# A gated linear attention head whose root is taken in two parts, with the first output turn inside the last gate projection

**Profiler page.** The page is one execution under the profiler, slowest core; times in us unless marked ns, Lnnn a source line. Parts: engine busy times, 40 slices in busy tenths (PEclk is TensorE's granted clock), DMA queues, the critical chain, the costliest instruction groups (busy, mean ns, idle before and its releaser), DMA issues.

```text
span 2471.6 us, 32993 instructions
## 1 busy us (share of the span) xinstructions
PE 2280.5 (92%) x11992; PEld 1902.0 (77%) x11992; DVE 1617.7 (65%) x1407; ACT 1274.8 (52%) x1268; POOL 513.6 (21%) x427
## 2 busy tenths in 40 slices
PE   6799999978999999996899899999969999999991
PEld 3688787867788878885899788888857788888870
DVE  4332424278888888886632465555678888888885
ACT  4432322256777777775422211111367787777762
POOL 1100000002323333331100222123112333322311
PEclk8899999988999999998899999999989999999995
DMA  4302110138999999998432322121179999999985
GB/s 151 105 18 62 45 51 11 37 120 307 359 374 375 374 365 365 379 373 311 133 137 84 93 73 72 55 76 56 55 253 363 365 379 376 379 369 373 365 296 208
DMA packets 135960, 539.94 MB, mean 218 GB/s; under 512 B 29440, under 2 KB 62208, under 8 KB 85216
## 3 DMA queue, kind: packets, MB, share of 16 engines
q1 hardware_dynamic: 101792, 449.11, 49.4%
q0 software_dynamic: 34112, 90.07, 10.2%
HBM read 516.03 MB, written 56.62 MB: 232 GB/s over the span
## 4 chain that ended last, share of the span: by engine, by line
PE 61%; DMA 16%; DVE 10%; ACT 7%; issue 5%; POOL 0%; POOLq 0%; DVEq 0%; ACTq 0%; SPq 0%
DMA raw<-in_moe_w_dram 14%; PE ps_pj L461 13%; PE ps_pj L463 12%; PE ps_pj L462 12%; PE ps_tr L461 6%; PE ps_tr L463 5%; PE ps_tr L462 5%; DVE w_lo L435 5%; ACT w_hi L429 4%; PE ps_tr L1604 1%; PE ps_aux L1239 1%; PE ps_tr L986 1%; PE ps_aux L979 1%; DVE x_sb L1916 1%; DVE xt_lo L1651 1%
## 5 line engine op out<-in xcount | busy, mean ns | idle before, releaser
L435 DVE TENSOR_TENSOR w_lo<-raw,w_hi 128x2048 fp32r<-128x2048 f32 x424 | 973.1, 2298 | 277.4 <-ACT w_hi L429 272.8
L429 ACT ACTIVATE w_hi<-raw 128x2048 fp32r<-128x2048 f32 x424 | 812.1, 1916 | 359.0 <-DMA raw<-in_moe_w_dram 174.3
L461 PE MATMUL ps_pj<-w_hi,xt_hi 128*128 128x512 f32 x1024 | 411.1, 401 | 5.0 <-DVE xt_lo L1651 4.7
L463 PE MATMUL ps_pj<-w_hi,xt_lo 128*128 128x512 f32 x1024 | 405.8, 396 | 0.0
L462 PE MATMUL ps_pj<-w_lo,xt_hi 128*128 128x512 f32 x1024 | 404.9, 395 | 0.0
L461 PE MATMUL ps_pj<-w_hi,ht_hi 128*128 128x256 f32 x1024 | 294.0, 287 | 2.3 <-ACT v_out L1264 2.3
L463 PE MATMUL ps_pj<-w_hi,ht_lo 128*128 128x256 f32 x1024 | 289.2, 282 | 0.0
L462 PE MATMUL ps_pj<-w_lo,ht_hi 128*128 128x256 f32 x1024 | 289.1, 282 | 0.0
L461 PEld LDWEIGHTS ps_pj<-w_hi,xt_hi 128*128 128x128 f32 x1024 | 194.6, 190 | 49.0 <-DVE xt_lo L1651 5.5
L463 PEld LDWEIGHTS ps_pj<-w_hi,xt_lo 128*128 128x128 f32 x1024 | 193.3, 189 | 45.4
L462 PEld LDWEIGHTS ps_pj<-w_lo,xt_hi 128*128 128x128 f32 x1024 | 193.9, 189 | 42.9
(11 more groups left out here) (271 smaller groups left out, 3288.9 us busy)
## 6 DMA issues: line engine op xcount, KB each, us to landing
raw<-in_moe_w_dram SPq DMA_DIRECT2D x384, 1024.0 KB
raw<-in_sgu_w_in_dram SPq DMA_DIRECT2D x16, 1024.0 KB
raw<-in_gla_w_in_dram SPq DMA_DIRECT2D x8, 1024.0 KB
h_rows<-raw POOLq DMA_DIRECT2D x16, 512.0 KB, 2.9
half<-y_rows POOLq DMA_DIRECT2D x16, 512.0 KB, 4.5
v_rows<-v_out POOLq DMA_DIRECT2D x8, 1024.0 KB, 4.6
raw<-in_sgu_w_out_dram SPq DMA_DIRECT2D x8, 1024.0 KB
v_s<-v_rows POOLq DMA_DIRECT2D x8, 1024.0 KB, 5.6
```

The source lines that it names most:

```text
L429: act.activation(m.w_hi[b % ring][:], m.raw[:, b % RAW, :], ACT.Copy).then_inc(st.hi, 1)
L435: dve.tensor_tensor(m.w_lo[b % ring][:], m.raw[:, b % RAW, :], m.w_hi[b % ring][:].bitcast(F32), ALU.subtract).then_inc(st.split, 1)
L461: pe.matmul(out, hi_l, hi_r, start=first, stop=False)
L463: return pe.matmul(out, lo_l, hi_r, start=False, stop=last)
```

**Old kernel.**

| What | Value |
| --- | --- |
| median of 3 runs | 2469.16 us (2467.87 to 2473.16) |
| the profiled execution | 2473.31 us, its span 2471.6 us |
| busy PE, DVE, ACT, POOL | 92%, 65%, 52%, 21% of the span |
| mean granted TensorE clock | 0.963 |
| the root of a head (ACT, L1061), 4 times | 0.30 us each, at 167.4 to 494.8 us |
| its table load, and that of the last SiLU | 1.28 us each |
| the reciprocal (DVE, L1114), 4 times | 0.20 us each |
| one gated tile (DVE, L1117), 32 times | 0.48 us each |
| VectorE idle ahead of the reciprocal | 12.6 us in 4 times |

**Computes.**

```python
def step(state, inp):
    q_, k_, v_, g_ = inp
    b = jnp.cumsum(g_, axis=2)
    b_end = b[:, :, -1:, :]
    k_dec = k_ * jnp.exp(b_end - b)
    att = jnp.einsum('bhtk,bhsk->bhts', q_, k_dec)
    o = (jnp.einsum('bhtk,bhkv->bhtv', q_ * jnp.exp(b_end), state)
         + jnp.einsum('bhts,bhsv->bhtv', att, v_))
    new_state = (jnp.exp(b_end)[:, :, 0, :, None] * state
                 + jnp.einsum('bhsk,bhsv->bhkv', k_dec, v_))
    return new_state, o
...
o = rmsnorm(o, head_g).reshape(B, S, GLA_HV)
o = o * jax.nn.silu(r.astype(jnp.float32))
return o.astype(h.dtype) @ w_out
```

**Patch.** The root of a head is taken for tiles 0 to 6 after the square of tile 6 and for tile 7 later, each with a reciprocal of its own. The turn of tile 0 (of tiles 0 and 1 in the last head) is put in the middle of the last gate projection, after four of its eight column blocks. Its high part is taken ahead of the second root and the last SiLU. VectorE scales the last gate and takes the second reciprocal ahead of tile 4 (in the last head after the first pair's low part and the router's split). The count of one semaphore per head goes from 2 to 3.

```diff
--- before.py
+++ after.py
@@ -796,11 +796,13 @@
     pe.wait_ge(s.n_lo, n * TILES + (g + 1) * TILES // 2 + 2)
 
 
-def project(pe, s, n, out, stationary, moving):
+def project(pe, s, n, out, stationary, moving, between=None):
 
 
     group_free(pe, s, n)
     for c in range(DC):
+        if c == DC // 2 and between is not None:
+            between()
         last = three(pe, out, stationary(c, 0), stationary(c, 1), moving(c, 0), moving(c, 1), c == 0, c == DC - 1)
     last.then_inc(s.pj_full, 1)
 
@@ -949,10 +951,10 @@
         ht = [m.ht_hi, m.ht_lo]
         first = h * HEAD_GROUPS
 
-        def rows(n, t, slot):
+        def rows(n, t, slot, between=None):
             project(pe, s, first + n, m.pj[t % 2][:, 0:DV],
                     lambda c, part: ht[part][:, c, t * P:(t + 1) * P],
-                    lambda c, part: w[part][slot][:, c * SLICE:(c + 1) * SLICE])
+                    lambda c, part: w[part][slot][:, c * SLICE:(c + 1) * SLICE], between)
 
         wait_split(pe, s.w, h * 4 + GLA_AT)
         for g in range(4):
@@ -987,8 +989,6 @@
                           m.q_t[:, c * CHUNK:(c + 1) * CHUNK], m.state[:, c % 2, :],
                           start=True, stop=True).then_inc(s.o_mm, 1)
 
-        rows(12 + TILES - 1, TILES - 1, 0)
-
         def turn(t):
             pe.wait_ge(s.og, h * TILES + t + 1 + TILES)
             pe.wait_ge(s.ot_lo, h * TILES + t + 1)
@@ -1006,12 +1006,9 @@
                     last = pe.transpose(m.ps[0][:, (2 * k + c) * P:(2 * k + c + 1) * P], o[:, c, :], m.ident[:])
             last.then_inc(s.ot_tr, 2)
 
+        rows(12 + TILES - 1, TILES - 1, 0, lambda: turn_pair(0) if last_head else turn(0))
         wait_split(pe, s.w, h * 4 + GLA_AT + 3)
         ot = [m.ot_hi, m.ot_lo]
-        if last_head:
-            turn_pair(0)
-        else:
-            turn(0)
         for t in range(TILES):
             if t + 1 < TILES and not last_head:
                 turn(t + 1)
@@ -1050,6 +1047,10 @@
             act.wait_ge(s.og, h * TILES + t + 1)
             act.activation(m.rg[:, t, :], m.pj[t % 2][:, 0:DV], ACT.Silu).then_inc(s.pj_act, 1)
 
+        def root(a, b):
+            act.wait_ge(s.o_evac, h * TILES + b + 2)
+            act.activation(m.ostd[:, a:b], m.oss[:, a:b], ACT.Sqrt, scale=1.0 / DV, bias=m.eps[:, 0:1]).then_inc(s.o_std, 1)
+
         for t in range(TILES):
             if t < TILES - 1:
                 gate(t)
@@ -1057,24 +1058,32 @@
             act.activation(m.o[:, t, :], m.tr[t % 2][:, 0:DV], ACT.Copy)
             act.wait_ge(s.o_evac, h * TILES + t + 2)
             act.activation(m.tr[t % 2][:, BANK:BANK + DV], m.tr[t % 2][:, 0:DV], ACT.Square, accum_out=m.oss[:, t:t + 1]).then_inc(s.o_evac, 1)
-        act.wait_ge(s.o_evac, h * TILES + TILES + 2)
-        act.activation(m.ostd[:], m.oss[:], ACT.Sqrt, scale=1.0 / DV, bias=m.eps[:, 0:1]).then_inc(s.o_std, 1)
+            if t == TILES - 2:
+                root(0, TILES - 1)
+
+        def pair_hi(t):
+            act.wait_ge(s.ot_tr, h * TILES + t + 2)
+            act.activation(m.ot_hi[:, t:t + 2, :], m.ps[0].rearrange("p (t v) -> p t v", t=2),
+                           ACT.Copy).then_inc(s.ot_hi, 2)
+
+        def turned_hi(t):
+            act.wait_ge(s.ot_tr, h * TILES + t + 1)
+            act.activation(m.ot_hi[:, t, :], m.ps[t % 2][:, 0:DV], ACT.Copy).then_inc(s.ot_hi, 1)
+
+        if last:
+            pair_hi(0)
+        else:
+            turned_hi(0)
+        root(TILES - 1, TILES)
         gate(TILES - 1)
         if last:
-            def pair_hi(t):
-                act.wait_ge(s.ot_tr, h * TILES + t + 2)
-                act.activation(m.ot_hi[:, t:t + 2, :], m.ps[0].rearrange("p (t v) -> p t v", t=2),
-                               ACT.Copy).then_inc(s.ot_hi, 2)
-
-            pair_hi(0)
             for t in range(TILES):
                 if t % 2 == 0 and t + 2 < TILES:
                     pair_hi(t + 2)
                 leave_act_step(act, m, s, 0, t, HEADS)
         else:
-            for t in range(TILES):
-                act.wait_ge(s.ot_tr, h * TILES + t + 1)
-                act.activation(m.ot_hi[:, t, :], m.ps[t % 2][:, 0:DV], ACT.Copy).then_inc(s.ot_hi, 1)
+            for t in range(1, TILES):
+                turned_hi(t)
                 if t == TILES // 2:
                     split_hi(act, m, s.w, 4, raw_count(h, 4, 4))
             split_hi(act, m, s.w, 5, raw_count(h, 4, 5), (s.y_full, h * TILES + TILES))
@@ -1092,7 +1101,7 @@
         split_lo(dve, m, s.w, 2, h * 4 + GLA_AT + 2)
         dve.wait_ge(s.k_tr, h + 1)
         dve.tensor_tensor(m.kd[:], m.tr[0][:].rearrange("p (t k) -> p t k", t=TILES), m.dec[:], ALU.mult).then_inc(s.kd, 1)
-        dve.wait_ge(s.head_step, h * 2 + 1)
+        dve.wait_ge(s.head_step, h * 3 + 1)
         def gate_gain(t):
             dve.wait_ge(s.pj_act, h * HEAD_GROUPS + 12 + t + 1 + 2)
             dve.tensor_tensor(m.rg[:, t, :], m.rg[:, t, :], m.head_g[:], ALU.mult).then_inc(s.rgh, 1)
@@ -1110,9 +1119,18 @@
                 split_lo(dve, m, s.w, 3, h * 4 + GLA_AT + 3)
             if c % 2 == 1 and c < CHUNKS - 1:
                 gate_gain(c // 2)
-        dve.wait_ge(s.o_std, h + 1)
-        dve.reciprocal(m.orstd[:], m.ostd[:]).then_inc(s.head_step, 1)
-        dve.wait_ge(s.head_step, h * 2 + 2)
+        def inverse(k, a, b):
+            dve.wait_ge(s.o_std, h * 2 + k + 1)
+            dve.reciprocal(m.orstd[:, a:b], m.ostd[:, a:b]).then_inc(s.head_step, 1)
+            dve.wait_ge(s.head_step, h * 3 + k + 2)
+
+        def last_gate():
+            gate_gain(TILES - 1)
+            inverse(1, TILES - 1, TILES)
+            dve.wait_ge(s.rgh, h * TILES + TILES)
+
+        inverse(0, 0, TILES - 1)
+        dve.wait_ge(s.rgh, h * TILES + TILES - 1)
         def gated(t):
             dve.scalar_tensor_tensor(m.o[:, t, :], m.o[:, t, :], m.orstd[:, t:t + 1], m.rg[:, t, :],
                                      ALU.mult, ALU.mult).then_inc(s.og, 1)
@@ -1123,13 +1141,11 @@
                               m.ot_hi[:, t:t + 2, :].bitcast(F32), ALU.subtract).then_inc(s.ot_lo, 2)
 
         if last:
-            dve.wait_ge(s.rgh, h * TILES + TILES - 1)
             for t in range(4):
                 gated(t)
-            gate_gain(TILES - 1)
-            dve.wait_ge(s.rgh, h * TILES + TILES)
             pair_lo(0)
             router_split(dve, m, s, 0, step)
+            last_gate()
             def gated_pair(t):
                 gated(t)
                 gated(t + 1)
@@ -1142,10 +1158,9 @@
             leave_dve_end(dve, m, s, 0, step)
             return
         for t in range(TILES + 2):
-            if t == 1:
-                gate_gain(TILES - 1)
+            if t == TILES // 2:
+                last_gate()
             if t < TILES:
-                dve.wait_ge(s.rgh, h * TILES + (TILES - 1 if t < TILES - 1 else TILES))
                 gated(t)
             if 1 <= t <= TILES:
                 dve.wait_ge(s.ot_hi, h * TILES + t)
```

**Estimate beforehand.** TensorE was taken to set the pace, with one hole per head. Filling holes, 7.5 us, plus restored clock, 6.6 us, summed to 14.1 us, to 2455; predicted 2455.5 us, range 2450 to 2462.

**Outcome.** The edit saved 0.56% of the run time.

The changed kernel takes 2461.97 us, median of 12 runs (2454.54 to 2465.79), beside 2474.54 us for the kernel before in its 12 runs (2467.87 to 2485.1). The ratio is 0.9944, 95% interval 0.9928 to 0.9961, so 13.9 us less than before (9.7 to 17.8). Of the nine runs of the kernel with the filled hole (under the experiments), one took 2612.12 us at a granted clock of 0.827, and the ratio given there leaves it out.

The account below looks back on a forecast made before the run.

Parts of the forecast that it names:

- a clock that still falls: Behind the heads' former holes: if TensorE's granted clock drops despite the change, the kernel takes about 2461.5 us.
- The chain through the root: Last gate projection: early seven-tile root gives the first gated tile at 166.35, before the projection's middle at 166.7; no turn stall.
- the other side: Inside the last projection: the turn waits behind the new table load, the hole splits in two, the clock falls; 2471 us.
- The hole: Between last gate projection and first output product: gain 1.8 us in each of three heads, 2.1 in the last, 7.5 us.
- The clock: Output products behind each hole: without the hole the clock should not fall from full to half; 6.6 us come back.
- Nothing later hides it: Stages after the holes: the gain is kept, since head weights are loaded long ahead at a DMA share under 0.1.

**Why the prediction was right.**

**The main cause.** The first output turn now stands in the middle of the last gate projection, and a root over seven of the eight tiles has its input ready there in time. The gain comes from the ends of the four heads, where TensorE stood idle between the last gate projection and the first output product. From the start of the last gate matmul to the start of the first output product it was 2.59 us in the first head and is 0.28 us. The traces show the four ends 14.5 us shorter (109.12 to 105.51 us for a head, three times, and 3.69 us in the last), and the measured ratio of 0.9944 (0.9928 to 0.9961) is 13.9 us. Of the 14.5 us, about 8.5 us are the hole itself and 6.0 us are TensorE's clock, which fell to half speed behind the hole (granted clock 0.51 and 0.50) and no longer does (1.00).

**The amount.** 2455.5 us was forecast from a before of 2469.16 us, a gain of 13.7 us; the sum in the text was 14.1 us. Measured were 2461.97 us, at the upper edge of the range 2450 to 2462, because the kernel before itself took 2474.54 us in the runs beside it; against that it is 12.6 us by medians and 13.9 us by the ratio. That the median lies within the range, by 0.03 us, is luck. It also lies next to the 2461.5 us that the prediction gave for a clock that still falls, so the time alone doesn't tell the two forecasts apart; the granted clock of 1.00 behind the former holes does.

**The chain through the root.** Forecast: an early root over seven tiles has the first gated tile ready before the middle of the last projection, so the turn doesn't stall. So it was: the root starts at 165.44 us, the middle is reached at 167.2 us, and the turn follows the matmul ahead of it by 0.12 us and the projection goes on 0.16 us later, without a wait. Even the last head, for which 0.2 us of stall were allowed, had none (the matmul ahead starts at 483.60 us, the turn at 483.72 us, the next matmul at 484.12 us). With the root of seven tiles moved back behind tile 7 TensorE waited 1.71 us in the middle of the projection and the gain at the heads fell from 14.5 to 6.1 us. That stall was what the prediction feared for the other side, and the early root is what avoids it. The prediction had the clock fall on that way too, to 2471 us in all; it did not fall there (granted 1.00), though the kernel took 2472.45 us beside 2475.49 us for the one before.

**The hole.** Forecast 1.8 us in each of three heads and 2.1 us in the last, 7.5 us. It was 8.5 us (14.5 less the clock's 6.0). The first head alone gives 2.06 us (2.59 - 0.28 us, less 0.25 us for the turn inside the projection). The term was sized too small because two turns and their switching were put at about 0.8 us; in the trace of the changed kernel each moves the next matmuls by about 0.25 us (they start at 167.08, 167.36 and 167.57 us around the turn, where 0.12 us from one to the next is usual), 0.5 us in all, and the last head's stall did not come. The 1.0 us too little here and the 0.6 us too much for the clock went opposite ways, so that the sum of 14.1 us came out nearer to the 14.5 us than its terms did.

**The clock.** Forecast 6.6 us, from 3.5 us at half clock in each of three heads and 3.1 us in the last. It was 6.0 us: the first output tile takes 3.07 us in place of 4.61 us in the first head and 3.16 us in place of 4.49 us in the last. The term was 0.6 us too large: half the clock doesn't double the time of this work, as the output matmuls stand 0.43 us apart behind the hole and 0.23 us apart at full clock, so each gives back 0.20 us, less than half. That the idle hole makes the clock fall was only argued in the forecast. It is shown by the kernel before with five or six useless matmuls put into the hole: the hole stayed 2.59 us, the granted clock behind it read 1.00 instead of 0.51, and the heads' ends became 6.1 us shorter. The Trainium skill, TensorE: Matmul & The Clock Gate, in Part 1 (The HAM clock gate), section "Wait — 56ns, not 53.3ns?", gives the two levels as 1.2 and 2.4 GHz, with 512-column matmuls 426.7 ns apart at the low one and 215.7 ns at the high one. This trace agrees on the low one (0.43 us apart behind the hole) and has 0.23 us at the high one, with a weight load for every matmul.

**All parts of the change are needed.** Taking one away costs 4.6 us at the heads (turn behind the projection), 7.3 us (high part behind the last SiLU) or 8.4 us (first root behind tile 7); the three add up to 20.3 us, more than the 14.5 us that all bring, since they lie in one chain: each one put back leaves a wait of its own. With the high part behind the SiLU, which waits for the end of the projection, the first output product waits 0.97 us, and in the last head 1.80 us with the clock at half speed behind it. These sizes are read at the heads of one profiled execution each. By the whole kernel's ratios (0.9965, 0.9969 and 0.9983 beside 0.9944) all three gain less than the changed kernel, but only the last one's interval (0.9967 to 1.0000) is clear of the changed kernel's.

**Nothing later hides it.** The forecast was that later stages shift along, because the weights of a head are loaded long ahead at a DMA share under 0.1. The share is 0.00 to 0.02 around the holes but 0.50 from 185 to 205 us, so that figure holds at the holes and not over a head; still, TensorE waits for no transfer in the four heads of either trace. The first store of the next layer's rows is 14.1 us earlier (509.27 to 495.19 us). In the one profiled execution of each kernel the stage from there to the first sum of an expert's output onto the rows, at the entry of the next mixer, took 660.6 us before and 663.0 us after, and the span ended 12.3 us earlier. But with the same code in that stage it took 661.0, 668.6, 661.7 and 656.7 us in the four other kernels, so the 2.4 us are within what it varies by, and a loss there is not shown. The same variation may stand behind the kernel with the matmuls put into the hole, whose ratio of 0.9961 is 9.7 us (6.2 to 13.1) where its heads give 6.1 us.

**What stays open.** Which pauses cost the clock. In the kernel before it fell in the first three heads behind 0.28 and 1.19 us of idle with a turn between them, and in the last behind 0.64 and 1.57 us, likewise with a turn between. It also fell behind one idle stretch of 1.80 us ahead of the last head's output products (high part put back). It did not fall behind single stretches of 0.69, 0.97 and 1.54 us ahead of output products, nor behind 1.71 and 2.01 us in the middle of a projection. So pauses longer than some that cost the clock left it alone: the length alone doesn't tell, and no run separated length from where or when the pause falls. What is shown is that the hole of the kernel before costs the clock when it is idle and doesn't when it is filled.

**What to carry to other kernels.**

A hole of TensorE is paid twice when the clock falls behind it: here 8.5 us went with the holes themselves and 6.0 us more with the half-speed work behind them. Follow the hole back to its first step, and ask for how many of the inputs that step really waits; here a root of seven tiles of eight could start while the last tile was still in work, and a small second root is nearly free (0.29 us, no table load of its own if it stands ahead of the table change). Then order the in-order queues along that chain: the dependent turn into the middle of independent matmuls, and the short copy ahead of the activation that waits for their end.

**What the runs showed of the hardware that was not expected.**

Useless matmuls put into the hole shortened the kernel before by themselves: 5 + 5 + 5 + 6 = 21 of them, of 512 columns each, gave 6.1 us at the heads and a ratio of 0.9961 (0.9947 to 0.9975).

A copy or square between a root and a root costs no table load: the second root starts at 168.03 us right behind the high part's copy at 167.65 us. A change of table delays the next activation by 1.29 us (load at 164.15 us, root at 165.44 us). The Trainium skill, ScalarE: Activation LUTs, section What ACT_TABLE_LOAD costs, has 1283 ns for the load, with which the 1.28 us here agree, and a drain of about 1380 ns beside it, 2.66 us in all. Here the load began 0.02 us after the instruction ahead of it had ended (163.94 + 0.19 us), so by this measurement the switch costs about 1.3 us.

A turn of one tile (two 128x128 transposes) between two matmuls of an open accumulation group, into another bank, costs 0.25 us and no more, and a pair of tiles (four transposes) delays the next matmul by 0.40 us (483.60 to 484.12 us, where 0.12 us is usual); the group goes on behind it.
